# More weight slots over the last keys, earlier releases of the late slots, and two norms' weights loaded later, in an eight-core encoder layer

## The chip, the cores and the metric

The kernel runs as one program on all 8 cores of one Trainium2 chip. Every core works on its own 128 of the 1024 tokens and loads nearly all of the weights itself; the cores exchange nothing. The time is device microseconds of the slowest core. Cores 0 to 3 are one die, 4 to 7 the other.

## The reference

One layer of a bidirectional encoder, in float32, with sequence length 1024 and width 1024:

```python
h = rmsnorm(x, g_mix)
u = h @ w_in                                   # [fourier | q | k | v], 4096 columns
y_f = fourier_mix(u_f) @ w_fourier_out         # 2-D DFT over positions and 128 channels
y_a = diff_attention(q, k, v, lam, slopes, subln_g, lambda_init) @ w_attn_out   # 8 heads
gates = sigmoid(h @ w_branch_gate + b_branch_gate)
x = x + (gates[0] * y_f + gates[1] * y_a) @ w_o
h2 = rmsnorm(x, g_ffn)
x = x + (silu(h2 @ w_ffn_gate) * (h2 @ w_ffn_up)) @ w_ffn_down      # 2816 wide
h3 = rmsnorm(x, g_ple)
x = x + sigmoid(h3 @ w_ple_gate) * (p @ w_ple_proj)
return rmsnorm(x, g_final)
```

## The kernel before, in words

Every float32 product is made of three passes over rounded halves: `hi*hi`, `hi*lo` and `lo*hi`. The weights come as a stream of 148 chunks of 128 x 1024 float32 (512 KB each), in the order of use. A chunk goes through three steps. SyncE issues its DMA into a raw slot (`w_raw`). ScalarE casts it into one of 6 `w_hi` buffers. VectorE subtracts, `w_lo = w_raw - w_hi`, in place over the raw slot. Then TensorE uses both, and at the end of the chunk it increments `chunk_done`, which releases the slots. Chunks are called by their index here, 0 to 147.

The order of the program is written out by hand in `schedule()`, a list of steps such as `("FG", 5, 1)`; each engine walks through this list and does its part of each step. The names: `Q`, `K`, `V` products of queries, keys, values; `U`, `UT`, `CH`, `F` the Fourier branch; `AT` and `QT` transposes; `G` branch gates; `S` scores of a head, `T` transposes of its probabilities, `PV` its values; `A` attention output; `mT` transposes of the merged rows; `O` the product with `w_o`; `FG`, `FU`, `gT`, `D` gate, up, transposes and down product of the feed-forward block; `PP`, `PG` the last gated product. Six feed-forward blocks follow each other; the last is half as wide.

Two tables, `HIGHS` for ScalarE and `LOWS` for VectorE, say for every step how many chunks must be cast or subtracted by then: one number for a point ahead of the step's own work, further ones for later points in it. The engine makes the missing chunks there. Both engines run in order, so a cast whose chunk has not landed holds back everything behind it.

SyncE's queue is one list too. There are 10 raw slots (`RAW_SLOTS`) from the start and 6 more (`MORE_SLOTS`) from chunk `WIDER` = 60 on, in memory that attention has used. The first `SCORE_SLOTS` = 2 of these are loaded when all scores are done (`score_done`, 16 counts), the other four when the last piece of the last pair's values is done (`V`, 3, 3). Ahead of chunk 60 the queue issues `x_own`, `gain_ffn`, `p_raw`, `gain_ple` and `gain_final`, at `score_done` as well. A later chunk waits until the slot that it takes has been released, with 16 slots that is the chunk 16 places earlier.

Of the kernel before, what the change touches and what calls it, by code (L numbers as in the profile page):

```python
# [17 lines left out]
P = 128  # L18
SEQ = 1024
D = 1024  # L20
# [5 lines left out]
HEADS = 8  # L26
HD = 64
PAIRS = HEADS // 2
# [8 lines left out]
RAW_SLOTS = 10  # L37
HI_SLOTS = 6

SCORE_SLOTS = 2  # L40
WARMING = 18
MORE_SLOTS = 6
# [179 lines left out]
def ready_for(done):  # L222
# [10 lines left out]
    "turned": (2, 2, 2, 2, 2, 2, 2, 2), "squares": (2, 4, 4, 4, 4, 4, 4, 4), "roots": (5, 6, 7, 8, 8),  # L233
# [39 lines left out]
LOWS = {  # L273
    "turned": (2, 2, 2, 2, 2, 2, 2, 4), "folds": (4, 4, 5), "roots": (5, 5, 5, 7, 9), ("Q", 0, 0): (9, 10),
# [42 lines left out]


# [1349 lines left out]
```

## Time and profile before

| | us |
|---|---|
| median of 3 runs | 447.76 |
| lowest and highest of them | 446.71, 463.15 |
| the profiled execution, whole | 450.24 |
| its span on the slowest core, core 2 | 448.1 |
| the spans of cores 0 to 7 | 443.4, 442.1, 448.1, 442.5, 443.2, 446.9, 439.0, 445.0 |
| core 2: TensorE busy | 429.2 (96%) |
| core 2: VectorE busy, ScalarE busy | 318.8 (71%), 259.1 (58%) |
| core 2: DMA | 91.98 MB, mean 205 GB/s |

The profiled execution takes 2.1 us more than its span. The spans of the cores differ by 9 us although all do the same work. All times in the trace count from the first instruction of that core. The busy time of TensorE is that of its matmuls, whose ends are modelled and overlap.

### The profile page before, as it was taken

The page shows a single profiled execution, that of the slowest core. Times are in us where ns is not written, and L with a number is a line of the kernel's source. Part 1 is how long each engine was busy: PE and PEld are TensorE (multiplying, and loading weights), DVE is VectorE, ACT ScalarE, POOL GpSimd, SP SyncE. Part 2 cuts the span into 40 slices and gives each one's busy share as a digit, 9 for nine tenths or more (in the row PEclk, how much of TensorE's full clock was granted, in tenths as well). Part 3 has the DMA queues.
Part 4 walks back from the last instruction along what each step waited for, and adds up shares of the span by engine and source line. Part 5 has one row for each costly group of instructions (what it writes and reads, how often), then busy time and mean ns, then how long its engine had stood idle before and what let it go on. Part 6 is the DMA issues. An engine that isn't in the chain of part 4 may idle for free.

```text
span 448.1 us, 6452 instructions; the slowest of 8 cores (439.0 to 448.1 us)
## 1 busy us (share of the span) xinstructions
PE 429.2 (96%) x2418; PEld 366.7 (82%) x2418; DVE 318.8 (71%) x434; ACT 259.1 (58%) x362; POOL 20.9 (5%) x48
## 2 busy tenths in 40 slices
PE   7799998999999999999999999998999999998893
PEld 5589886898678899988998799986778888887783
DVE  3647799989785564247452387378999988978894
ACT  4577467758745225133522354277689876877692
POOL 0005000010000000000000000020000000000021
PEclk9899999999999999999999999999999999999898
DMA  7999639998991010210103114579999999999941
GB/s 220 311 332 321 213 128 298 312 326 252 321 301 65 1 49 1 94 48 6 42 1 94 48 47 102 195 233 310 340 343 328 306 338 345 313 318 342 343 177 47
DMA packets 26669, 91.98 MB, mean 205 GB/s; under 512 B 3472, under 2 KB 4496, under 8 KB 26640
## 3 DMA queue, kind: packets, MB, share of 16 engines
q1 hardware_dynamic: 26640, 91.58, 63.0%
q8 instruction: 20, 0.33, 0.3%
q14 instruction: 9, 0.07, 0.0%
HBM read 91.04 MB, written 0.52 MB: 204 GB/s over the span
## 4 chain that ended last, share of the span: by engine, by line
PE 79%; DMA 9%; DVE 6%; ACT 2%; issue 1%; POOL 1%; SPq 0%; POOLq 0%; ACTq 0%; DVEq 0%
PE banks L1267 70%; DMA w_raw<-in_stream_dram 6%; PE banks L1464 3%; PE banks L1291 3%; DMA x_raw<-in_x_turned_dram 3%; PE banks L1436 2%; DVE w_lo L957 1%; DVE v L1031 1%; DVE k_scaled L1019 1%; DVE x_tile L975 1%; DVE probs L1157 1%; DVE folded_lo L957 1%; ACT w_hi L780 0%; POOL o_rstd L711 0%; DVE probs L1115 0%
## 5 line engine op out<-in xcount | busy, mean ns | idle before, releaser
L957 DVE TENSOR_TENSOR w_lo<-w_raw,w_hi 128x1024 fp32r<-128x1024 f32 (+2 forms) x150 | 174.0, 1203 | 11.5 <-ACT w_hi L780 10.0
L780 ACT CAST w_hi<-w_raw 128x1024 fp32r<-128x1024 f32 x146 | 148.4, 1050 | 34.1 <-DMA w_raw<-in_stream_dram 17.4
L1267 PE MATMUL banks<-w_hi,h_hi 128*128 128x256 f32 (+1 forms) x304 | 92.1, 303 | 0.5 <-DVE w_lo L957 0.5
L1267 PE MATMUL banks<-w_hi,h_lo 128*128 128x256 f32 (+1 forms) x304 | 91.3, 300 | 0.0
L1267 PE MATMUL banks<-w_lo,h_hi 128*128 128x256 f32 (+1 forms) x304 | 91.2, 300 | 0.0
L1267 PEld LDWEIGHTS banks<-w_hi,h_hi 128*128 128x128 f32 x304 | 58.1, 191 | 3.3 <-issue 1.0
L1267 PEld LDWEIGHTS banks<-w_hi,h_lo 128*128 128x128 f32 x304 | 58.1, 191 | 2.0
L1267 PEld LDWEIGHTS banks<-w_lo,h_hi 128*128 128x128 f32 x304 | 58.1, 191 | 1.9
L1267 PE MATMUL banks<-h_hi,w_hi 128*128 128x512 f32 x128 | 51.4, 402 | 3.6 <-DVE h_lo L970 2.6
L1267 PE MATMUL banks<-h_hi,w_lo 128*128 128x512 f32 x128 | 50.4, 394 | 0.0
L1267 PE MATMUL banks<-h_lo,w_hi 128*128 128x512 f32 x128 | 50.4, 394 | 0.0
L1267 PE MATMUL banks<-w_hi,x1t_hi 128*128 128x512 f32 (+1 forms) x96 | 36.4, 379 | 0.0
L1267 PE MATMUL banks<-w_hi,x1t_lo 128*128 128x512 f32 (+1 forms) x96 | 35.8, 372 | 0.0
L1267 PE MATMUL banks<-w_lo,x1t_hi 128*128 128x512 f32 (+1 forms) x96 | 35.7, 371 | 0.0
L881 ACT ACTIVATE probs<-probs,neg_max 128x1024 f32<-128x1024 f32 x16 | 18.4, 1153 | 25.0 <-DVE neg_max L1161 24.0
L1267 PEld LDWEIGHTS banks<-h_hi,w_hi 128*128 128x128 f32 x128 | 24.4, 191 | 9.7 <-DVE h_lo L970 3.0
L808 ACT CAST k_hi<-k_scaled 128x512 fp32r<-128x512 f32 x16 | 9.7, 622 | 33.4 <-DVE k_scaled L1019 33.4
L1019 DVE TENSOR_TENSOR k_scaled<-banks,root_row 128x512 f32<-128x512 f32 x16 | 10.8, 686 | 25.1 <-PE banks L1267 25.1
L1267 PEld LDWEIGHTS banks<-h_hi,w_lo 128*128 128x128 f32 x128 | 24.3, 190 | 5.3
L1267 PEld LDWEIGHTS banks<-h_lo,w_hi 128*128 128x128 f32 x128 | 24.5, 191 | 4.6
L1267 PEld LDWEIGHTS banks<-w_hi,x1t_hi 128*128 128x128 f32 x96 | 18.1, 188 | 3.2 <-issue 0.2
L1267 PEld LDWEIGHTS banks<-w_hi,x1t_lo 128*128 128x128 f32 x96 | 18.1, 188 | 3.2
(211 smaller groups left out, 674.1 us busy)
## 6 DMA issues: line engine op xcount, KB each, us to landing
w_raw<-in_stream_dram SPq DMA_DIRECT2D x148, 512.0 KB, 10.1
x_tile<-in_x_pairs_dram SPq DMA_DIRECT2D x8, 512.0 KB, 13.6
x_raw<-in_x_turned_dram SPq DMA_DIRECT2D x7, 512.0 KB, 14.1
x_first<-in_x_first_dram SPq DMA_DIRECT2D x1, 516.0 KB, 4.8
gain_mix<-in_g_mix_dram SPq DMA_DIRECT2D x1, 512.0 KB, 17.1
gate_f<-in_b_branch_gate_dram SPq DMA_DIRECT2D x1, 512.0 KB, 5.1
distance<-const_distance_dram SPq DMA_DIRECT2D x1, 512.0 KB, 5.2
gate_a<-in_b_branch_gate_dram SPq DMA_DIRECT2D x1, 512.0 KB, 10.4
```

The lines of the kernel that those rows point to most:

```text
L780: nc.scalar.copy(w_hi_buf[HI_SLOT[i]][:], w_raw[SLOT[i]][:]).then_inc(w_hi, 1)
L808: nc.scalar.copy(k_hi[c % 2][:, half(n)], k_scaled[c % 2][:, half(n)]).then_inc(k_his, 1)
L881: nc.scalar.activation(probs[i][:], probs[i][:], ACT.Exp, bias=neg_max[:, col], scale=2.0 ** -(c + 1), accum_out=exp_sum[:, col]).then_inc ...
L957: return nc.vector.tensor_tensor(dst, src, hi.bitcast(F32), ALU.subtract)
L975: nc.vector.scalar_tensor_tensor(x_tiles[2 * j][:], x_tiles[2 * j + 1][:], ratio[:, j:j + 1], x_tiles[2 * j][:], ALU.mult, ALU.add).then_i ...
L1019: nc.vector.tensor_tensor(k_scaled[c % 2][:, half(n)], src, root_row[:, half(n)], ALU.mult)\
L1031: ins = nc.vector.scalar_tensor_tensor(v2[:, t, 1, :], turn_bank(TURN[s])[:, 2 * P * i:2 * P * (i + 1)], root_of(t), v2[:, t, 0, :].bitcas ...
L1157: nc.vector.tensor_tensor_reduce(probs[i][:], banks[:, 2 * i:2 * i + 2, :].rearrange("p b n -> p (b n)"), distance[:], 1.0, -3.0e38, ALU.a ...
L1267: ins = nc.tensor.matmul(out_ap, a, b, start=first and q == 0, stop=last and q == 2)
L1291: ins = nc.tensor.transpose(bank(out_bank, f * P, (f + 1) * P), src[:, f * P:(f + 1) * P], ident)
L1436: ins = nc.tensor.matmul(bank(2 * i + n), q[rows, c, :], keys_of[rows, half(n)], start=m == 0, stop=m == 2)
L1464: ins = nc.tensor.matmul(dst, w, v, start=k == q == 0, stop=k == TT - 1 and q == 1)
```

## The change

It has four parts.

- **Three more slots.** `SCORE_SLOTS` goes from 2 to 5 and `MORE_SLOTS` from 6 to 9. The new slots lie over `distance` (176 K) and over the keys of the odd heads (136 K and 140 K). The five now wait for `score_done` and for `biased`, 16 counts, which VectorE sends when it has read the last scores with `distance`.
- **Earlier releases.** The four late slots lie over tokens 2 to 5 of `h_hi` (8 K to 20 K). Two of them now wait for the second piece of the last values (`V`, 3, 1) and two for the third (`V`, 3, 2), instead of the fourth.
- **The two norms' weights later.** `gain_ple` and `gain_final` move to 52 K and 56 K, over `gated_a` and `merged`, and are issued behind the second `mT` with a semaphore of their own, `gains_in`. The output `y` moves from 176 K to 24 K.
- **New tables.** `HIGHS` and `LOWS` are written anew. Many entries differ by 1 to 3.

```diff
-SCORE_SLOTS = 2
+SCORE_SLOTS = 5
 WARMING = 18
-MORE_SLOTS = 6
+MORE_SLOTS = 9
...
-    ("Q", 0, 0): (10, 10), ("AT", 0): (10, 10), ("AT", 1): (10, 10), ("Q", 0, 1): (10, 10), ("U", 0, 0): (10, 12),
+    ("Q", 0, 0): (6, 6), ("AT", 0): (9, 9), ("AT", 1): (9, 9), ("Q", 0, 1): (10, 10), ("U", 0, 0): (10, 10),
...
-        raw_at = [RAW + 4 * K * r for r in range(RAW_SLOTS)] + [n * K for n in (184, 200, 8, 12, 16, 20)]
+        raw_at = [RAW + 4 * K * r for r in range(RAW_SLOTS)] + [n * K for n in (184, 200, 176, 136, 140, 8, 12, 16, 20)]
...
-        gain_ple = place("gain_ple", 136 * K, [P, D])
-        gain_final = place("gain_final", 140 * K, [P, D])
+        gain_ple = place("gain_ple", 52 * K, [P, D])
+        gain_final = place("gain_final", 56 * K, [P, D])
...
-        y = place("y", 176 * K, [P, D])
+        y = place("y", 24 * K, [P, D])
...
                 if WIDER <= j < WIDER + SCORE_SLOTS:
 
                     sp.wait_ge(score_done, 2 * HEADS)
+                    sp.wait_ge(biased, 2 * HEADS)
                 elif WIDER <= j < WIDER + MORE_SLOTS:
 
-                    sp.wait_ge(chunk_done, USED["V", PAIRS - 1, 3])
+                    dead = (j - WIDER - SCORE_SLOTS) // 2
+                    sp.wait_ge(*product_done(("V", PAIRS - 1, 1 + dead)))
...
+                if j == loaded_until(("mT", 1)):
+
+                    sp.wait_ge(st_done, ST_AT["mT", 1] + 1)
+                    sp.dma_start(gain_ple[:], g_ple.to_broadcast([P, D])).then_inc(gains_in, 16)
+                    sp.dma_start(gain_final[:], g_final.rearrange("(a d) -> a d", a=1).to_broadcast([P, D]))\
+                        .then_inc(gains_in, 16)
                 load_chunk(j)
...
-                    sp.dma_start(gain_ple[:], g_ple.to_broadcast([P, D])).then_inc(late_in, 16)
-                    sp.dma_start(gain_final[:], g_final.rearrange("(a d) -> a d", a=1).to_broadcast([P, D]))\
-                        .then_inc(late_in, 16)
...
-                    dve.wait_ge(late_in, 80)
+                    dve.wait_ge(late_in, 48)
...
+                    dve.wait_ge(gains_in, 32)
```

SyncE's queue where the extra slots come in, before. The names are the tiles with their buffer number (`w_raw10` is the first extra slot) and a running number; in brackets stand the semaphores waited for.

```order
L691 DMA x_own_186<-in_x_mine_dram 128x1024 [waits score_done]
L692 DMA gain_ffn_187<-in_g_ffn_dram 128x1024
L693 DMA p_raw_190<-in_p_dram 128x256
L694 DMA gain_ple_188<-in_g_ple_dram 128x1024
L695 DMA gain_final_189<-in_g_final_dram 128x1024
L631 DMA w_raw10_67<-in_stream_dram 128x1024 [waits score_done]
L631 DMA w_raw11_68<-in_stream_dram 128x1024 [waits score_done]
L631 DMA w_raw12_69<-in_stream_dram 128x1024 [waits chunk_done]
L631 DMA w_raw13_70<-in_stream_dram 128x1024 [waits chunk_done]
L631 DMA w_raw14_71<-in_stream_dram 128x1024 [waits chunk_done]
L631 DMA w_raw15_72<-in_stream_dram 128x1024 [waits chunk_done]
L631 DMA w_raw6_63<-in_stream_dram 128x1024 [waits chunk_done]
```

The same place after the change.

```order
L699 DMA x_own_192<-in_x_mine_dram 128x1024 [waits score_done]
L700 DMA gain_ffn_193<-in_g_ffn_dram 128x1024
L701 DMA p_raw_196<-in_p_dram 128x256
L633 DMA w_raw10_67<-in_stream_dram 128x1024 [waits biased,score_done]
L633 DMA w_raw11_68<-in_stream_dram 128x1024 [waits biased,score_done]
L633 DMA w_raw12_69<-in_stream_dram 128x1024 [waits biased,score_done]
L633 DMA w_raw13_70<-in_stream_dram 128x1024 [waits biased,score_done]
L633 DMA w_raw14_71<-in_stream_dram 128x1024 [waits biased,score_done]
L633 DMA w_raw15_72<-in_stream_dram 128x1024 [waits v_part]
L633 DMA w_raw16_73<-in_stream_dram 128x1024 [waits v_part]
L633 DMA w_raw17_74<-in_stream_dram 128x1024 [waits v_part]
L633 DMA w_raw18_75<-in_stream_dram 128x1024 [waits v_part]
```

Five chunks instead of two come right behind the scores, and the two gains have left; they now stand 16 chunks further down, ahead of chunk 85.

VectorE in the steps `AT`, `Q` 0, `U` 0 and `QT` 0, before: `w_lo9` is chunk 9, and the next `w_lo0`, `w_lo1`, `w_lo4`, `w_lo5` are the chunks 10 to 13.

```order
L957 TENSOR_TENSOR w_lo9_82<-w_raw9_66,w_hi5_56 128x1024
L957 TENSOR_TENSOR at_lo_127<-banks,at_hi_126 128x512 x2
L1019 TENSOR_TENSOR k_scaled1_141<-banks,root_row_124 128x512 x2
L1040 SCALAR_TENSOR_TENSOR q_nat_117<-banks,turned_root_161,packed_153 128x512
L957 TENSOR_TENSOR k_lo0_142<-k_scaled0_140,k_hi0_138 128x512 x2
L957 TENSOR_TENSOR w_lo0_73<-w_raw0_57,w_hi0_51 128x1024
L957 TENSOR_TENSOR w_lo1_74<-w_raw1_58,w_hi1_52 128x1024
L957 TENSOR_TENSOR w_lo4_77<-w_raw4_61,w_hi4_55 128x1024
L957 TENSOR_TENSOR w_lo5_78<-w_raw5_62,w_hi5_56 128x1024
L957 TENSOR_TENSOR q_lo_151<-banks,q_hi_150 128x512
```

VectorE at the same steps after the change.

```order
L962 TENSOR_TENSOR at_lo_133<-banks,at_hi_132 128x512 x2
L962 TENSOR_TENSOR w_lo9_85<-w_raw9_66,w_hi5_56 128x1024
L1024 TENSOR_TENSOR k_scaled1_147<-banks,root_row_130 128x512 x2
L1045 SCALAR_TENSOR_TENSOR q_nat_123<-banks,turned_root_167,packed_159 128x512
L962 TENSOR_TENSOR k_lo0_148<-k_scaled0_146,k_hi0_144 128x512 x2
L962 TENSOR_TENSOR w_lo0_76<-w_raw0_57,w_hi0_51 128x1024
L962 TENSOR_TENSOR q_lo_157<-banks,q_hi_156 128x512
L962 TENSOR_TENSOR w_lo1_77<-w_raw1_58,w_hi1_52 128x1024
L962 TENSOR_TENSOR w_lo4_80<-w_raw4_61,w_hi4_55 128x1024
L962 TENSOR_TENSOR w_lo5_81<-w_raw5_62,w_hi5_56 128x1024
```

Chunk 9 has moved behind `at_lo`, and `q_lo` from behind chunk 13 to behind chunk 10.

## Rows read from the trace of the kernel before

**Rows 1.** The page, busy tenths in 40 slices of 11.2 us, core 2

```profile
PE   7799998999999999999999999998999999998893
...
DMA  7999639998991010210103114579999999999941
```

**Rows 2.** Stretches, core 2: length, busy PE, PEld, DVE, ACT, POOL, PEclk, DMA share, GB/s

```profile
273.00:277.00 4.00, 4.00 (x35) 3.93 (x34) 3.97 (x6) 1.00 (x1) 0.00 (x0) 1.00 0.50 122
277.00:288.00 11.00, 11.00 (x94) 11.00 (x93) 6.02 (x14) 4.96 (x11) 0.00 (x0) 1.00 0.84 257
288.00:292.00 4.00, 4.00 (x33) 3.87 (x32) 0.00 (x0) 1.57 (x3) 0.00 (x0) 1.00 0.00 0
292.00:300.00 8.00, 8.00 (x57) 7.36 (x56) 6.12 (x9) 5.83 (x10) 1.22 (x2) 1.00 0.75 230
...
331.00:395.00 64.00, 64.00 (x292) 53.01 (x291) 58.97 (x56) 52.26 (x57) 0.74 (x2) 1.00 1.01 325
...
417.00:421.00 4.00, 4.00 (x13) 3.11 (x12) 3.76 (x4) 3.11 (x5) 0.00 (x0) 0.57 1.03 363
```

**Rows 3.** The chain that ended last, core 2: start us, us, what

```profile
273.73 11.52 PE banks L1267 x96
...
379.25 15.01 PE banks L1267 x66
...
394.27 18.92 DMA w_raw<-in_stream_dram
...
414.16 0.47 ACT silu L933
...
415.88 4.36 PE banks L1267 x12
```

**Rows 4.** TensorE, core 2: timeline row with idle time before it, and waits

```profile
415.88 0.50 PE L1267 MATMUL banks<-w_hi,gt_hi 128*128 128x512 f32 x1 [2.65 <-DVE gt_lo L957]
...
PE banks L1267 <- DVE h_lo L970: 2.6, 1, 2.6
```

**Rows 5.** TensorE's waits (total, times, longest): core 5 two rows, core 6 one

```profile
PE banks L1267 <- DVE gt_lo L957: 3.1, 1, 3.1
PE banks L1267 <- DVE w_lo L957: 2.5, 3, 1.0
...
PE banks L1267 <- DVE gt_lo L957: 0.9, 1, 0.9
```

**Rows 6.** SyncE's queue in order of time, core 2, 273 to 296 us

```profile
273.20 0.33 SPq L691 DMA_DIRECT2D x_own<-in_x_mine_dram  x1
...
276.81 2.21 SPq L631 DMA_DIRECT2D w_raw<-in_stream_dram  x2
...
291.47 4.27 SPq L631 DMA_DIRECT2D w_raw<-in_stream_dram  x7
```

**Rows 7.** VectorE in order of time, core 2: end of the last `biased` instruction

```profile
277.08 0.08 DVE L1157 DVE_READ_ACCUMULATOR2_ANT row_max<- 128x1 f32 x1
```

**Rows 8.** `w_raw` on core 2: issues in 181 to 270, 300 to 331, 385 to 395 us

```profile
DMA to landing us min/median/max: 3.1/3.2/4.3
...
DMA to landing us min/median/max: 9.0/9.7/11.7
...
DMA to landing us min/median/max: 17.7/18.2/18.9
```

**Rows 9.** TensorE in order of time, core 2, 65.9 to 72.3 us

```profile
67.77 0.47 PE L1267 MATMUL banks<-w_hi,at_hi 128*128 128x512 f32 x1 [0.52 <-issue]
...
72.00 0.47 PE L1267 MATMUL banks<-w_hi,at_hi 128*128 128x512 f32 x1 [0.81 <-DVE w_lo L957]
```

**Rows 10.** VectorE in order of time, core 1, 38 to 80 us

```profile
67.19 4.62 DVE L957 TENSOR_TENSOR w_lo<-w_raw,w_hi 128x1024 fp32r<-128x1024 f32 x4
71.73 0.67 DVE L957 TENSOR_TENSOR q_lo<-banks,q_hi 128x512 fp32r<-128x512 f32 x1
```

**Rows 11.** The page's costliest groups, core 2: busy, mean ns of one, idle before

```profile
L957 DVE TENSOR_TENSOR w_lo<-w_raw,w_hi 128x1024 fp32r<-128x1024 f32 (+2 forms) x150 | 174.0, 1203 | 11.5 <-ACT w_hi L780 10.0
```

More of the change, by code:

```diff
@@ L232 @@
 HIGHS = {
-    "turned": (2, 2, 2, 2, 2, 2, 2, 2), "squares": (2, 4, 4, 4, 4, 4, 4, 4), "roots": (5, 6, 7, 8, 8),
[34 rows of a table removed]
+    "turned": (2, 2, 2, 2, 2, 2, 2, 2), "squares": (3, 4, 4, 4, 4, 4, 4, 4), "roots": (5, 5, 5, 6, 6),
[34 rows of a table added]
     ("FG", 5, 1): (135, 135), ("gT", 4): (135, 135), ("FU", 5, 0): (135, 135), ("FU", 5, 1): (135, 135),
[3 rows of a table removed]
[3 rows of a table added]
     ("PG", 2, 0): (148, 148)}
 LOWS = {
-    "turned": (2, 2, 2, 2, 2, 2, 2, 4), "folds": (4, 4, 5), "roots": (5, 5, 5, 7, 9), ("Q", 0, 0): (9, 10),
[6 rows of a table removed]
+    "turned": (2, 2, 2, 2, 2, 2, 2, 4), "folds": (4, 4, 5), "roots": (5, 5, 5, 6, 6), ("Q", 0, 0): (6, 6),
[6 rows of a table added]
     ("S", 1): (41, 41, 41, 41), ("T", 0, 1): (41, 41), ("G", 2, 1): (41, 41), ("K", 2, 0): (41, 41, 41),
[2 rows of a table removed]
[2 rows of a table added]
     ("PV", 1): (44, 44), ("OS", 1): (44, 44), ("K", 3, 1): (44, 44, 44), ("ON", 1): (44, 44),
     ("V", 1, 0): (44, 44), ("T", 2, 0): (44, 44), ("S", 3): (44, 44, 44, 44), ("T", 2, 1): (44, 44),
[2 rows of a table removed]
[2 rows of a table added]
     ("ON", 2): (46, 46), ("T", 3, 1): (46, 46), ("K", 5, 0): (46, 46, 46), ("S", 4): (46, 48, 48, 48),
@@ L488, in encoder_layer @@
         lam_in, sub_in = sem("lam_in"), sem("sub_in")
-        distance_ld, chan_ld, late_in = sem("distance_ld"), sem("chan_ld"), sem("late_in")
+        distance_ld, chan_ld, late_in, gains_in = sem("distance_ld"), sem("chan_ld"), sem("late_in"), sem("gains_in")
         bias_in = [sem(f"bias_in{n}") for n in range(2)]
@@ L1489, in _ @@
                     elif kind == "pT":
-                        pe.wait_ge(late_in, 80)
+                        pe.wait_ge(late_in, 48)
                         pe.wait_ge(t_los, len(T_AT))
```

138 rows, old and new, of tables (HIGHS, LOWS) are left out of this document.

## The prediction

> **What bounds the kernel now.** I read the page's slices first. TensorE's digit is 9 in nearly every slice, and the DMA digit is 9 only at the start, up to the first attention heads, and again from about 290 us to 430 us [rows 1]. So TensorE sets the pace, and the question is where its few idle microseconds lie. Where it works it is fed back to back: 66 matmuls of 512 columns take 15.01 us in the chain, 227 ns each [rows 3]; a chunk of weights is six of them, 1.36 us, and with the transposes between the blocks about 1.40 us. A faster supply can't shorten that, it can only close gaps.
>
> The second view is the table of stretches. A chunk is 524,288 bytes. From 331 to 395 us the DMA engines are full (share 1.01) at 325 GB/s, so a chunk takes them 1.61 us while TensorE uses one up in 1.40 us [rows 2]. The stream therefore falls behind by 0.2 us per chunk. The time from issue to landing shows the debt: median 9.7 us around 300 to 331 us and 18.2 us around 385 to 395 us, against 3.2 us in the quiet attention phase [rows 8]. Before that phase of debt there is unused transfer time: 122 GB/s in 273 to 277, 257 in 277 to 288, nothing in 288 to 292, 230 in 292 to 300 [rows 2]. That is 0.49 + 2.83 + 0 + 1.84 = 5.16 MB in 27 us where 8.78 MB would have fitted at 325 GB/s: 3.62 MB or 11.1 us of transfer time left unused.
>
> The third view is the chain. It leaves TensorE at 394.27 us for 18.92 us of `w_raw` DMA, comes back over the silu of ScalarE at 414.16, and TensorE resumes at 415.88 [rows 3]. ScalarE runs in order: the last gate's silu and the cast `gt_hi` stand behind the cast of the chunk with index 134, which lands at 413.2 us. TensorE waits 2.65 us for `gt_lo` there [rows 4]. Just behind this gap the granted clock is 0.57 over 417 to 421 us, which is the 1.2 GHz level for most of that stretch [rows 2]: (1 - 0.57) x 4.0 = 1.72 us more. Together the late stream costs the slowest core, core 2, 2.65 + 1.72 = 4.37 us. Core 5 loses 3.1 us on the same wait, core 6 only 0.9 us [rows 5].
>
> **The change part by part.** *Three more slots over the last scores, four late slots released earlier.* SyncE's queue issues `x_own` at 273.20 us, when the last scores are done; today it issues two chunks at 277 and then stands until 291.47 us for the last values piece [rows 6]. Now five chunks wait in addition for the last `biased`, whose instruction ends at 277.1 us [rows 7], so they are issued from about 277.2 instead of 276.8: 0.4 us later, under transfers of `x_own` and `gain_ffn` that are still moving, cost nothing. The next two chunks wait for the second values piece, which ends halfway through the 11.52 us from 273.73, so at 279.5 us, and the two after them for the third, 285.2 us [rows 3]; both were at 291.5. The work queued is 1.18 MB (`x_own`, `gain_ffn`, `p_raw`) and nine chunks, 5.9 MB: 18 us at 325 GB/s, enough from about 275 to 293 us, and at 291.5 the ordinary slots begin to come free. So the stretches from 277 on fill up. The slow first 4 us stay as they are: 4 - 0.49/0.325 = 2.5 us of the 11.1 us is not recovered. That leaves 11.1 - 2.5 = 8.6 us. The two norms' weights leave this stretch, 1.05 MB or 3.2 us, which chunks now use: 8.6 + 3.2 = 11.8 us of lead for the stream. About 1.2 us of it is lost again around 301 to 306 us, where the DMA has caught up with the slots and each chunk waits for one to be released: I take 10.6 us at the chunk with index 84.
>
> *The two norms' weights, issued behind the second `mT`.* They go ahead of the chunk with index 85, at about 319 us, take their 3.2 us of full DMA and push every later chunk back by it: 10.6 - 3.2 = 7.4 us of lead left. SyncE waits there for `st_done`, but the transposes of the second `mT` come before the step that releases the slot of chunk 85, so nothing queued behind it waits longer. Their readers are far off: `gain_ple` is first read at the end of the last `D`, over 90 us later. VectorE's wait for 48 instead of 80 on `late_in` was never late, so it is worth nothing.
>
> *What the lead is worth.* The gap at 413.2 us is 2.65 us, and every link of it (cast, silu, `gt_hi`, `gt_lo`) hangs on the landing, so a lead of 2.65 us or more closes it. With 7.4 us there are 4.7 us to spare. What is late next is then VectorE. In 331 to 395 us it is busy 58.97 of 64 us [rows 2], and its part for one chunk is 1.20 us against 1.40 us of TensorE [rows 11]. It keeps up, as it did for the 64 us without a TensorE gap. I take the gap and the half clock behind it as gone: -4.37 us. The bounds are -1.0 (only part is closed, below) and -5.8 (core 5's kind of execution, 3.1 + 1.0 + 1.7 us, where 1.0 is core 5's longest wait for `w_lo`, at 397 us) [rows 5].
>
> One rule of the Trainium skill bears on this. Its page HBM Reference, section Specifications (TRN2), gives about 358 GB/s per core when both cores of a pair stream. By that figure a chunk would take 1.46 us, nearly TensorE's 1.40, the debt over the roughly 50 chunks before the gap would be 3 us instead of 10, and there would be hardly a gap to win; the change would come out at about no gain. The trace disagrees: 325 GB/s with the engines full [rows 2].
>
> *The two tables.* They move casts (`HIGHS`) and subtractions (`LOWS`) by a few places. Most moves lie in attention, where the chunks are ready 15 us or more before use, or shift by one instruction: nothing. The one place without slack is around 55 to 75 us, where VectorE is busy without a break and TensorE waits 0.81 us for `w_lo` before 72.00 us [rows 9]. VectorE's total work ahead of that chunk (index 10) is the same in both orders, so that wait stays, and the 0.52 us just before may shrink into it: zero. But `q_lo` now stands between the chunks with indices 10 and 11. On core 1 four subtractions run from 67.19 and `q_lo` takes 0.67 us after them [rows 10]. In the new order the second chunk is ready at 67.19 + 1.15 + 0.65 + 1.15 = 70.2 us instead of 69.5. TensorE starts the first at 68.6 us and needs the second 1.36 us later, at 70.0: +0.25 us. For the whole retabling I keep -0.5 (core 2's ScalarE cast ahead of `v`, which the new order drops) to +1.5 (a few such places in a row).
>
> **The sum.** Against the profiled execution, 450.24 us with a span of 448.1: 450.24 - 2.65 - 1.72 + 0.25 = 446.1 us. The slowest core should stay core 2: its other loss is 2.6 us at the start [rows 4], which the change does not touch, and core 5 would stand at 446.9 - 5.8 = 441.1. Against the median of 447.76 us it is 447.76 - 4.1 = **443.6 us**, 0.9% less.
>
> **The rivals.** *A, another engine takes the place of the DMA.* Once the data are there, ScalarE's and VectorE's orders decide. VectorE is busy 92% from 331 to 395 us [rows 2], and near the end it has the two additions, the two gains and `x2t_lo` besides the chunks. If it delays the last blocks by half of what is won, and the half clock still follows, the gain is 2 us: 445.8 us. For it speaks that core 6, whose stream was least late, still waits 0.9 us for `gt_lo` [rows 5]. Against it: there too the cast of a chunk landing late stands ahead of `gt_hi`.
>
> *B, slower: the norms' weights cost more than the slots give.* The place is chunk 85, the price 3.2 us of lag on every later chunk, and it decides when the slots' lead is under 3.2 us at that point. That would need the late slots to stay empty, for instance because releases at 277 to 285 us don't reach an idle DMA. The gap at 413 us would then grow to about 5.9 us: 447.76 + 3.2 = 451.0 us. Against it stands the empty stretch of 288 to 292 us [rows 2].
>
> *C, it doesn't do what it says on the median.* The new tables lose in the first 130 us what is won late. To come out at 447.3 us they would have to lose 3.9 us there, more than twice my upper value for them; it would take several places like the one above, each with TensorE waiting.
>
> *D, more:* the lead also closes core 5's kind of waits and the early order gains 0.5 us: 447.76 - 6.3 = 441.5 us.
>
> **How the numbers follow.** Forecast 0.68, A 0.15, B 0.04, C 0.05, D 0.08. Leaving out B and the tail of C and of D, the range is 441.0 to 447.5 us; it takes in -5.8 with -0.5, and -1.0 with some of the +1.5. A difference of about 2% either way (438.8 and 456.7 us) is what a measurement of this kernel tells from no change. The forecast, A, C and D are all within it, and B too: faster 0.05, same 0.92, slower 0.03, the ends for a mishap outside the list.
>
> **What would show it.** In the profile after: no stretch without DMA between 277 and 300 us; the landing time at about 385 to 395 us well under 18 us; ScalarE hardly waiting for `w_raw` after 395 us; no wait for `gt_lo` over 1 us on any core and a granted clock of 1.00 until TensorE's last matmul, which on a core like core 2 comes near 437 instead of 441 us. The forecast is wrong if TensorE still stops near 410 us with the chunks landed in time (A), or if the gain is there late and is lost before 130 us (C).

## The result and the profile after

The changed kernel takes 444.78 us in the median of 9 runs (lowest 443.12), the kernel before 448.40 us on the same chip (lowest 446.71). The ratio is 0.9914, with a 95% interval of 0.9893 to 0.9935: a gain of 0.9%, real, and within the 2% band. The forecast was 443.6 us against 447.76, a ratio of 0.991. The profiled execution took 446.01 us with a span of 443.9 us on core 4. In some executions, of the kernel before too, cores of one die or of both ran at a lower clock (0.81) for part of the time: these executions are left out of every ratio, and of three profiles below only cores and stretches that this did not touch are read.

The page, core 4, TensorE's and the DMA's busy tenths and the granted clock, which answers to [rows 1]:

```profile
PE   7999898999999999999999999999999999999893
...
PEclk9999999999999999999999999999999999999997
DMA  7999479998991010310002114998999999999921
```

Before, the DMA line read 1 0 3 1 1 4 5 7 9 in front of its block of nines. Now it reads 2 1 1 4 9 9 8: the ramp is steeper and the block begins two slices earlier. The clock digit is 9 up to the last slice.

Core 2 again in the stretches of [rows 2]. In this execution it issues `x_own` at 268.90 instead of 273.20 us, so each stretch is 4.3 us earlier on the clock. That puts the first four at the same place in the program; in the last two the work is up to 3 us further on, since the waits in between are shorter or gone. The 4.3 us themselves are not the change's: on core 2 the kernel before had a wait of 2.6 us for `h_lo` at 18.4 us [rows 4] and half a clock around it, and this execution had neither; the first row below shows that half clock, before the change, and the others are after it. Columns: length, busy PE, PEld, DVE, ACT, POOL, PEclk, DMA share, GB/s.

```profile
17.90:21.30 3.40, 2.92 (x7) 2.34 (x8) 3.40 (x4) 2.67 (x3) 0.00 (x0) 0.50 1.00 348
...
268.70:272.70 4.00, 4.00 (x35) 3.93 (x34) 3.96 (x6) 1.27 (x2) 0.00 (x0) 1.00 0.60 198
272.70:283.70 11.00, 11.00 (x94) 11.00 (x93) 5.99 (x14) 6.05 (x12) 0.00 (x0) 1.00 0.96 272
283.70:287.70 4.00, 4.00 (x33) 3.87 (x32) 0.26 (x1) 1.57 (x3) 0.00 (x0) 1.00 1.01 324
287.70:295.70 8.00, 8.00 (x57) 7.36 (x56) 6.89 (x9) 4.88 (x9) 2.08 (x2) 1.00 1.01 321
326.70:390.70 64.00, 63.83 (x287) 52.38 (x286) 58.80 (x57) 51.65 (x57) 2.52 (x2) 1.00 0.99 335
412.70:416.70 4.00, 4.00 (x19) 3.32 (x18) 3.90 (x5) 2.44 (x3) 0.00 (x0) 1.00 1.02 355
```

The stretch of 4 us that had moved nothing now moves 324 GB/s. Over the 27 us the sum is 0.79 + 2.99 + 1.30 + 2.57 = 7.65 MB, against 5.16 MB. The last row is about the place of the half clock: 1.00 where [rows 2] had 0.57. SyncE's queue on core 2 shows where the bytes come from, against [rows 6]:

```profile
268.90 0.33 SPq L699 DMA_DIRECT2D x_own<-in_x_mine_dram  x1
...
273.11 21.26 SPq L633 DMA_DIRECT2D w_raw<-in_stream_dram  x14
```

From 273.11 us on the queue issues 14 chunks in 21 us with nothing else between them, where it had issued two and then stood until 291.47. The landing time at the place of the third row in [rows 8], core 2, issues in 381 to 391 us:

```profile
DMA to landing us min/median/max: 17.4/18.3/19.0
```

It has not fallen, though the waits have. On core 2 no wait for `gt_lo` is left. The worst core is now core 4, TensorE's waits (total, times, longest), for [rows 5]:

```profile
PE banks L1273 <- DVE w_lo L962: 3.8, 6, 1.6
PE banks L1273 <- DVE gt_lo L962: 1.7, 2, 1.0
...
PE banks L1297 <- DVE o_nat L1184: 0.5, 1, 0.5
```

Before, the eight cores had waited 0.9 to 3.5 us in all for `gt_lo`; after, four have no such wait, and cores 0, 3, 4 and 6 have 0.9, 1.2, 1.7 and 0.25 us. Ahead of TensorE's tail the clock had been halved for 3.4 us on three cores (0, 2, 5); after, on none. And two places at which the new tables act, TensorE on core 2, for [rows 9] and for the wait near 300 us:

```profile
68.25 0.47 PE L1273 MATMUL banks<-w_hi,at_hi 128*128 128x512 f32 x1 [1.63 <-DVE w_lo L962]
...
299.07 0.66 PE L1297 MATMUL banks<-packed,o_nat 128*128 128x128 f32 x4 [0.48 <-DVE o_nat L1184]
```

The same instruction of the kernel before:

```profile
303.97 0.66 PE L1291 MATMUL banks<-packed,o_nat 128*128 128x128 f32 x4 [1.08 <-DVE o_nat L1179]
```

The first place now costs 1.63 us and a gap of 0.1 us, where it was 0.52 + 0.81: about 0.4 us lost. The second gives 0.6 us back on all eight cores.

### The profile page after: what moved, and what is told of

Read it like the earlier page. It is cut to its first block, busy times and chain, and to the rows that moved or that the text cites. A ratio compares the mean times of both kernels' runs of the same rounds, so it can differ in the third digit from the quotient of the medians.

```text
span 443.9 us, 6459 instructions; the slowest of 8 cores (438.0 to 443.9 us)
## 1 busy us (share of the span) xinstructions
PE 426.0 (96%) x2418; PEld 363.8 (82%) x2418; DVE 318.9 (72%) x434; ACT 258.0 (58%) x362; POOL 25.1 (6%) x48
## 4 chain that ended last, share of the span: by engine, by line
PE 69%; DMA 11%; DVE 10%; ACT 4%; issue 2%; POOL 1%; SPq 1%; POOLq 0%; ACTq 0%; DVEq 0%
PE banks L1273 60%; DMA w_raw<-in_stream_dram 5%; DVE w_lo L962 4%; DMA x_raw<-in_x_turned_dram 3%; DMA x_tile<-in_x_pairs_dram 3%; PE banks L1470 3%; PE banks L1297 3%; PE banks L1442 3%; ACT w_hi L785 1%; DVE folded_lo L962 1%; SPq L636 1%; POOL shifted L714 1%; DVE h_lo L975 1%; DVE k_scaled L1024 1%; DVE v L1036 1%
## 5 line engine op out<-in xcount | busy, mean ns | idle before, releaser
L886 ACT ACTIVATE probs<-probs,neg_max 128x1024 f32<-128x1024 f32 x16 | 18.4, 1153 | 24.8 <-DVE neg_max L1166 23.8
L1024 DVE TENSOR_TENSOR k_scaled<-banks,root_row 128x512 f32<-128x512 f32 x16 | 10.8, 686 | 22.3 <-PE banks L1273 22.3
L1036 DVE SCALAR_TENSOR_TENSOR v<-banks,turned_root,v 128x256 fp32r<-128x256 f32 x8 | 3.9, 482 | 23.5 <-ACT v L821 23.5
## 6 DMA issues: line engine op xcount, KB each, us to landing
x_raw<-in_x_turned_dram SPq DMA_DIRECT2D x7, 512.0 KB, 12.5
gain_mix<-in_g_mix_dram SPq DMA_DIRECT2D x1, 512.0 KB, 18.4
```

Of the source, the lines that this page charges most:

```text
L886: nc.scalar.activation(probs[i][:], probs[i][:], ACT.Exp, bias=neg_max[:, col], scale=2.0 ** -(c + 1), accum_out=exp_sum[:, col]).then_inc ...
L1024: nc.vector.tensor_tensor(k_scaled[c % 2][:, half(n)], src, root_row[:, half(n)], ALU.mult)\
L1036: ins = nc.vector.scalar_tensor_tensor(v2[:, t, 1, :], turn_bank(TURN[s])[:, 2 * P * i:2 * P * (i + 1)], root_of(t), v2[:, t, 0, :].bitcas ...
```

## The measure used below: how early the data are

For each chunk I take the time at which TensorE finishes the chunk before it, less the time at which the chunk lands, both from the trace. Cast and subtraction need about 2.3 us of that (1.05 + 1.2 us). Mean over eight cores, in us (releases alone: cores 2 to 7):

| kernel | chunk 72 | 84 | 85 | 100 | 130 | ratio to before |
|---|---|---|---|---|---|---|
| before | 14.6 | 12.9 | 13.3 | 10.0 | 4.0 | 1 |
| slots alone | 19.2 | 17.7 | 13.5 | 10.6 | 5.2 | 1.000 |
| releases alone | 19.5 | 10.3 | 10.5 | 8.2 | 4.8 | 1.002 |
| the change | 25.0 | 19.8 | 15.9 | 13.2 | 7.2 | 0.991 |
| the change, old tables | 26.1 | 19.6 | 15.9 | 14.0 | 8.2 | 0.993 |
| 7 slots, norms' weights early | 21.5 | 17.1 | 17.4 | 14.4 | 8.5 | 0.993 |
| norms' weights at the end | 24.9 | 20.2 | 20.7 | 17.7 | 11.8 | 0.991, 0.993 |
| three more loads | 25.0 | 20.1 | 9.1 | 6.2 | 6.2 | 1.011 |

Two things about reading it. A wait of TensorE delays every later use and so raises all the numbers behind it. With three more loads the lowest value is not at chunk 130 but near 118, where it is 3.3 us (6.2 before, 8.9 for the change), just ahead of waits of 2.0 to 3.6 us. And in releases alone the norms' weights already stand ahead of chunk 82, so its columns 84 and 85 are both behind them; at chunk 79 it has 16.7 us against 14.1 before on the same cores.

The smallest value of a core tells whether it waits. I took it over the chunks 100 to 141, on 92 cores of twelve executions, with those of more loads left out. TensorE waited for `gt_lo` on every core with 6.14 us or less, and on none with 6.2 us or more, but for one wait of 0.25 us. So the limit in these traces is 6.2 us, well above the 2.3 us of cast and subtraction. A likely reason, not tested, is that the two engines have a fixed order of their own in between.

## The experiments

Three theories stood against each other. L: chunks that land earlier close the gap. T: the new tables do it. O: the order on ScalarE was the fault, and late data only its trigger.

**The tables alone.** The kernel before with both new tables and nothing else.

> The kernel before with the two new tables alone, slots and norms' weights as before. The changed kernel had a ratio of 0.991 to the one before. Theory L (lead of the stream): the gain comes from data that land earlier, so the tables alone give about nothing: ratio 0.998 to 1.003, that is 447 to 450 us against 448.4, TensorE still waits 2 to 3 us for gt_lo near 410 us on most cores, the wait for w_lo at 67 us is 1.6 us instead of 0.8 with the 0.5 us issue gap before it gone. Theory T (tables): the new order of casts and subtractions brings the gain: ratio 0.991 to 0.994 and no wait for gt_lo over 1 us.

Measured: ratio 1.000 (0.9977 to 1.0024). TensorE on core 0 still waits for `gt_lo`, twice:

```profile
PE banks L1267 <- DVE w_lo L957: 4.1, 4, 1.6
PE banks L1267 <- DVE gt_lo L957: 2.0, 2, 1.4
...
PE banks L1291 <- DVE o_nat L1179: 0.5, 1, 0.5
```

T falls. The size of the waits missed the expectation somewhat: 0 to 2.2 us per core instead of 2 to 3, with 0.5 to 1.6 us more near 396 us on four of the cores. The tables spread the lateness over two places and don't remove it. They bring the `o_nat` wait of 0.5 us and the `w_lo` wait of 1.6 us with them, which nearly cancel.

**Slots, releases and norms' weights alone.** The changed kernel with both old tables.

> The changed kernel with the two old tables: slots, releases and the place of the norms' weights are the new ones. Theory L: nearly the whole gain is there, ratio 0.989 to 0.993, wait for gt_lo under 1 us on all cores, wait for w_lo near 70 us back at 0.8 us with 0.5 us of issue gap before it, wait for o_nat near 298 us perhaps back at 1.1 us. Theory T: ratio 0.998 to 1.002, with waits for gt_lo of 2 us and more, since the cast of the chunk with index 134 again stands ahead of the silu.

Measured: ratio 0.9930 (0.9899 to 0.9961), nearly all of the gain. Six cores have no wait for `gt_lo`; core 7 has 1.5 us, and core 4 still has this, against the "under 1 us" of the expectation:

```profile
PE banks L1273 <- DVE w_lo L962: 3.3, 3, 1.5
PE banks L1273 <- DVE gt_lo L962: 1.6, 2, 1.4
PE banks L1297 <- DVE o_nat L1184: 1.1, 1, 1.1
```

**The order alone.** The kernel before with silu and `gt_hi` moved ahead of three casts. The first pair of lines is from `HIGHS`, the second from `LOWS`.

```diff
-("FG", 5, 1): (135, 135), ("gT", 4): (135, 135), ("FU", 5, 0): (135, 135)
+("FG", 5, 1): (132, 132), ("gT", 4): (132, 132), ("FU", 5, 0): (134, 135)
-("gT", 4): (134, 135)
+("gT", 4): (132, 134)
```

> The kernel before with four table entries changed, so that ScalarE makes silu and gt_hi in the last gate block behind the cast of the chunk with index 131 instead of 134, and VectorE gt_lo behind 131 instead of 133. The data land as late as before. Theory L says that the late data themselves set the end: without the wait for gt_lo TensorE comes to the last down product about 2.6 us earlier, needs its chunks 134 to 137 at 416.0, 416.7, 417.4 and 418.1 us on core 2, and the chunk 136 landed at 416.7 and 137 at 417.9, so with 2.2 us for cast and subtraction it waits some 2 us for w_lo there: ratio 0.996 to 1.000. The rival, theory O (the order was the fault, the debt of the DMA only its trigger): the gap goes and little takes its place, ratio 0.990 to 0.994, as the whole change.

Measured: ratio 1.0003 (0.9968 to 1.0039). TensorE on core 5:

```profile
412.75 0.44 PE L1291 MATMUL banks<-packed,gu 128*128 128x128 f32 x2 [0.72 <-DVE gu L1236]
...
415.35 0.50 PE L1267 MATMUL banks<-w_hi,gt_hi 128*128 128x512 f32 x1 [0.77 <-DVE gt_lo L957]
```

The single gap has become two, 1.5 us in sum, at the next places where VectorE stands behind a late chunk (`gu`, the second `gt_lo`). I had expected them at `w_lo` of the last down product. The interval leaves out the 0.990 to 0.994 that O asked for. It speaks against O, with a reserve: my edit left the chunk with index 135 ahead of `gu`, so an order that frees every one of these places was not tried.

**Releases alone, slots alone.** The first has 6 more slots instead of 9, and the early releases. The second has 9, and the old release. Both keep the new tables and the norms' weights behind the second `mT`.

```diff
-SCORE_SLOTS = 5
-MORE_SLOTS = 9
+SCORE_SLOTS = 2
+MORE_SLOTS = 6
```

```diff
-                    sp.wait_ge(*product_done(("V", PAIRS - 1, 1 + dead)))
+                    sp.wait_ge(chunk_done, USED["V", PAIRS - 1, 3])
```

> The changed kernel with 6 instead of 9 more slots (2 instead of 5 over the scores): the earlier releases, the later norms' weights and the new tables stay. By 291 us six chunks are issued instead of two before and nine in the changed kernel: four chunks or 6.4 us of transfers ahead of before, of which the norms' weights take back 3.2 us at the chunk with index about 82, and with 16 slots the next issue again waits for a release. Theory L: a part of the gain, waits for gt_lo of 1 to 2.5 us near 410 us, ratio 0.994 to 0.998. If the releases alone carry the change: 0.990 to 0.993. If the slots carry it: 0.998 to 1.003.

> The changed kernel with nine more slots, but the four late ones released as before, with the last piece of the last values. Without the early releases the same number of bytes is issued by 291 us less four chunks: 1.18 MB and five chunks (2.6 MB), against nine chunks. The queue holds 19 slots afterwards. Theory L: it lies between the version with releases alone (1.002) and the changed kernel (0.991), with 1 to 2.5 us of waits for gt_lo: ratio 0.994 to 1.000. If the number of slots is all that matters: as the changed kernel, 0.989 to 0.993.

Measured: releases alone 1.0021 (0.9979 to 1.0063), slots alone 1.0001 (0.9983 to 1.0020). I had expected a part of the gain from each, 0.994 to 0.998 and 0.994 to 1.000, and this missed: with the norms' weights at their new place, neither gives anything that can be measured, and both together give 0.9%. In each, one of the two holes stays open. The stretches below are shifted to the same places in the program as those of [rows 2], by 2.3 us (slots alone) and 4.6 us (releases alone). Slots alone, core 2, where the queue waits for the last values piece:

```profile
285.70:289.70 4.00, 4.00 (x33) 3.87 (x32) 0.28 (x1) 1.56 (x3) 0.00 (x0) 1.00 0.00 0
289.70:297.70 8.00, 8.00 (x56) 7.36 (x55) 6.89 (x9) 4.89 (x9) 2.08 (x2) 1.00 0.74 234
```

Releases alone, core 2, where 16 slots are used up and each issue waits for a release:

```profile
283.40:287.40 4.00, 4.00 (x32) 3.88 (x32) 0.29 (x1) 1.54 (x3) 0.00 (x0) 1.00 0.73 277
287.40:295.40 8.00, 8.00 (x56) 7.36 (x55) 6.90 (x9) 4.91 (x9) 2.08 (x2) 1.00 0.70 226
292.00:300.00 8.00, 7.51 (x44) 6.26 (x42) 6.22 (x9) 4.40 (x10) 3.30 (x4) 1.00 0.63 193
```

The one still has 4 us in which nothing moves, as before the change; the other moves 277 GB/s there, but 226 and then 193 GB/s behind it. The norms' weights then take what was won: at chunk 100 the slots alone are 0.6 us ahead of the kernel before, the releases alone 1.8 us behind it. What either part gives with the norms' weights at their old place was not run.

**More loads at the place of the norms' weights.** Six and three loads more of 512 KB, of `g_ffn` into dead memory, which nothing reads.

```diff
                         .then_inc(gains_in, 16)
+                    for tile in spare:
+                        sp.dma_start(tile[:], g_ffn.to_broadcast([P, D])).then_inc(spare_in, 16)
                 load_chunk(j)
```

> The changed kernel with six more loads of 512 KB (3.1 MB) into dead memory right behind the two norms' weights, ahead of the chunk with index 85; nothing reads them. At 1.61 us each they push the stream back by 9.7 us. Prediction's step: a lead of 7.4 us was left there, of which 2.65 was needed, so the stream is then 2.3 us later than in the kernel before: the wait for gt_lo comes back at about 5 us on core 2 and the half clock behind it, ratio 1.003 to 1.008 to the kernel before, 450 to 452 us. Theory T: the tables keep the gain, ratio 0.991 to 0.994. If the lead was larger than I say, the ratio stays under 1.

> The changed kernel with three more loads of 512 KB (1.6 MB, 4.8 us of full DMA) into dead memory behind the two norms' weights; nothing reads them. With six such loads TensorE first stood still at 342 us for 3.9 to 4.7 us (six of the eight cores), so of their 9.7 us some 5.4 us were spare at that point. Theory L with the spare of my prediction (4.7 us at 413 us): hardly any wait, ratio 0.990 to 0.994. Theory E (the debt goes on growing to the end of the stream, and four cores of the changed kernel still wait up to 1.75 us for gt_lo there, so nothing is spare at 413 us): no wait at 342 us, but 3 to 6 us of waits for w_lo and gt_lo between 400 and 420 us, ratio 1.000 to 1.010.

Measured with six: the cores with a mean granted clock of 0.98 or more took 452.7 us in the mean of all 8 runs, against 442.1 us for the kernel before: 11 us more where I had expected 2 to 4. There is no ratio for it. Measured with three: ratio 1.0111 (1.0059 to 1.0163), just above the 1.000 to 1.010 of theory E. The three loads took 15.9 - 9.1 = 6.8 us from the stream at chunk 85. With 7.4 us of lead there, as in the prediction, it would still be 0.6 us ahead of the kernel before; it is 13.3 - 9.1 = 4.2 us behind. So nothing like 4.7 us was spare. TensorE on core 5 with three:

```profile
404.48 0.76 PE L1278 MATMUL banks<-w_hi,x1t_hi 128*128 128x512 f32 x1 [3.56 <-DVE w_lo L967]
```

and on core 0 with six, followed by that core's stretches (columns as above):

```profile
346.45 0.77 PE L1278 MATMUL banks<-w_hi,x1t_hi 128*128 128x512 f32 x1 [3.94 <-DVE w_lo L967]
```

```profile
322.00:342.00 20.00, 19.83 (x92) 15.91 (x91) 16.33 (x18) 13.53 (x17) 2.53 (x2) 1.00 1.00 174
345.00:352.00 7.00, 5.55 (x14) 4.37 (x15) 5.16 (x5) 5.78 (x8) 0.00 (x0) 0.52 0.99 337
```

Two things are to be seen. The first row has full DMA engines (share 1.00) and 174 GB/s, while the extra loads go through. In the version of the seven slots (below), which has only chunks there, the same stretch of core 0 reads:

```profile
322.00:342.00 20.00, 19.83 (x91) 15.94 (x91) 18.80 (x20) 17.62 (x22) 2.54 (x2) 1.00 1.00 332
```

And with six loads, behind the gap of 3.94 us, the clock is 0.52 for 7 us.

**The norms' weights at the end of the stream.**

```diff
-                if j == loaded_until(("mT", 1)):
+                if j == FIRST["PP", 0, 0]:
                     sp.wait_ge(st_done, ST_AT["mT", 1] + 1)
                     sp.dma_start(gain_ple[:], g_ple.to_broadcast([P, D])).then_inc(gains_in, 16)
...
+            sp.dma_start(gain_final[:], g_final.rearrange("(a d) -> a d", a=1).to_broadcast([P, D]))\
+                .then_inc(final_in, 16)
```

The last two lines stand behind the last chunk.

> The changed kernel with the norms' weights moved once more: gain_ple is issued ahead of the chunk with index 138, gain_final behind the last chunk, each with a semaphore of its own. So the chunks 85 to 137 land up to 3.2 us earlier. Theory E (nothing spare at 413 us): the waits for gt_lo that are left, 0.93, 1.24, 1.75 and 0.25 us on cores 0, 3, 4 and 6, go to nearly nothing, ratio 0.986 to 0.990 to the kernel before, against 0.991 of the changed kernel. Theory L with 4.7 us spare: no difference to the changed kernel, 0.990 to 0.993. Against both: a new wait for the chunks 138 and 139 or for gain_ple near 418 us, ratio over 0.992.

Measured: ratio 0.9906 (0.9873 to 0.9938). A second version of it has, besides, the old entries up to the second `UT` in both tables:

> As the kernel with the norms' weights at the end of the stream, and in both tables the entries up to the second UT are the old ones, the rest the new ones. The old ones cost 0.5 us of issue gap and 0.8 us of w_lo wait near 65 us, the new ones 1.6 and 0.1 us; the wait for o_nat near 298 us (0.48 us with the new tables, 1.08 with the old) should stay at 0.48. So 0.3 to 0.4 us less than that kernel: ratio 0.985 to 0.989.

Measured: 0.9911 (0.9877 to 0.9945); the 0.3 us can't be told from nothing at this width. Both ratios lie above what I had expected, 0.986 to 0.990 and 0.985 to 0.989, though their intervals reach into these ranges. In both, no core waits for `gt_lo` at all, and the chunk 130 is there 11.8 us ahead of its use. The landing time on core 2, issues in 381 to 391 us, has fallen as well:

```profile
DMA to landing us min/median/max: 13.5/14.4/15.5
```

**Side by side on one chip.** The slots alone above came from this chip too. The changed kernel again, the norms' weights at the end, and a version with 7 more slots whose norms' weights stand ahead of them as they did before the change.

```diff
-SCORE_SLOTS = 5
-MORE_SLOTS = 9
+SCORE_SLOTS = 3
+MORE_SLOTS = 7
...
-        gain_ple = place("gain_ple", 52 * K, [P, D])
+        gain_ple = place("gain_ple", 136 * K, [P, D])
```

> The changed kernel once more, so that it stands on the same chip beside the other three. Ratio 0.989 to 0.994 to the kernel before, and between 0 and 2 us of waits for gt_lo near 410 us, another amount on each core.

> The version with gain_ple ahead of the chunk with index 138 and gain_final behind the last chunk, on the same chip as the changed kernel. Theory E: it is faster than the changed kernel by the waits for gt_lo that the slowest core has left, 1 to 2 us of 445: a ratio 0.002 to 0.005 lower. The rival: those waits lie on cores that are not the slowest by the time it counts, difference under 0.001.

> The changed kernel with two slots fewer (7 more instead of 9), whose memory holds the norms' weights, which are issued ahead of the extra slots as before the change. Up to 291 us the same bytes are queued, 5.9 MB, with 1.05 MB of norms' weights in place of two chunks, and nothing stands ahead of the chunk with index 85. Theory L (only bytes ahead of the last blocks count): two chunks less of lead, 3.2 us of norms' weights less of lag, so the same as the changed kernel, ratio 0.989 to 0.994. Theory S (slots in flight count, since each issue waits for a release): two slots fewer leave the DMA idle between releases around 295 to 310 us as with 16 slots, ratio 0.997 to 1.003.

Measured: the changed kernel 0.9927 (0.9904 to 0.9950), the norms' weights at the end 0.9933 (0.9910 to 0.9956), seven slots 0.9925 (0.9901 to 0.9948). All three are the same: the rival's case for the norms' weights at the end, and theory L for the seven slots. The changed kernel still waits for `gt_lo` on cores 1, 3 and 5, at most 1.20 us at once; the other two never. What makes their slowest core is something else, here core 5 of the second, TensorE's waits and the stretch behind them:

```profile
PE banks L1275 <- DVE w_lo L963: 3.9, 4, 1.9
PE banks L1275 <- DVE h_lo L976: 2.5, 1, 2.5
```

```profile
19.00:22.40 3.40, 3.40 (x9) 2.62 (x9) 3.39 (x4) 2.42 (x3) 0.00 (x0) 0.51 1.01 322
```

This core lost its time in the first 23 us, by two waits of 1.9 and 2.5 us for data at the start and half a clock for 3.4 us, and ended at 443.2 us beside 437.4 to 439.4 us for the seven others. No version here beats the changed kernel beyond what can be measured. The one with seven slots reaches the same time with two slots fewer and the norms' weights at their old place in the queue, and of its eight spans, 437.6 to 439.4 us, none stands out.

## Why the prediction came out

**The bound and the gap: right.** TensorE sets the pace, the late stream cost it the gap at `gt_lo` and the half clock behind it, and earlier data close it. The tables alone (1.000) and the rest alone (0.993) tell this from the other reading, that the tables do the work. On core 2 both losses, 4.37 us, are gone. Its span fell by more, from 448.1 to 439.1 us, but 4.3 us of that are the start that it drew.

**The lead: the step that missed.** I had 10.6 us at chunk 84, 3.2 us for the norms' weights, 7.4 us left, of which 4.7 to spare. The table above says 19.8 - 12.9 = 6.9 us at chunk 84 and 15.9 - 13.3 = 2.6 us at chunk 85. Two terms were mis-sized: the lead ahead of chunk 84, and the price of the norms' weights.

- The lead ahead of chunk 84 was 6.9, not 10.6 us. The bytes came as forecast: 2.5 MB more in the 27 us and 1.05 MB of norms' weights less among them, 3.5 MB or 10.9 us for the stream (forecast 11.8). But in the next 31 us the 19 slots are full, and the DMA moves what is released: 300 GB/s at a share of 0.95 on core 2 after, 330 at 1.00 before. That is 0.93 MB or 2.9 us given back, where I had put 1.2. It leaves 8.0 us on core 2, where the trace has 19.5 - 12.5 = 7.0 us; the last 1 us I can't place.
- The norms' weights cost more than their bytes. Between the landings of chunks 84 and 85 lie 5.8 us in the mean over the cores, and 1.3 us in the version that has them elsewhere: 4.5 us for two loads, not 3.2. With six more, 22.3 - 1.3 = 21.0 us for eight, 2.6 us each. The price differs by core, and it goes with who is left waiting. The two landings lie 7.0, 7.5 and 7.5 us apart on cores 0, 3 and 4, which are the three that kept waits for `gt_lo` of 0.9 us and more, and 4.1 to 5.6 us on the others. In the second execution cores 1, 3 and 5 have the most, 7.5, 6.6 and 6.4 us, and again they are the ones that wait. Core 4, the slowest, had 13.1 us at chunk 85 before and has 13.2 after: no lead at all.

So the spare was near nothing, and it shows twice. Four cores kept waits of up to 1.7 us in all, at smallest values of 4.6 to 6.2 us, and three more loads already turn the gain into a loss of 1.1%. The result held because 2.6 to 3.2 us of lead in the mean was just what a gap of 2.65 us asks for, and that is luck: a third of the forecast 7.4 us was left.

**The sum: right in size.** 446.01 us against a forecast of 446.1 for the profiled execution. That is closer than its terms, and luck as well. The slowest core is core 4 and not core 2, whose TensorE ends at 432.2 us and not near 437; and the tables' term was +0.25 where the places say +0.4 at 68 us and -0.6 at 299 us. The second of these I had put among the moves that cost nothing.

**The checks.** No stretch without DMA between 277 and 300 us: right. Clock at 1.00 to TensorE's last matmuls: right on all cores. No wait for `gt_lo` over 1 us: 1.0 on core 4, but 1.2 us in the second execution, a near miss. "Landing time well under 18 us": wrong, 18.3 us. That was a bad check. With 19 slots a chunk is issued earlier into a longer queue, and it lands earlier although its landing takes about as long: on core 2 the chunk 130 was issued 21.1 us ahead of its use before and 25.1 us after, and landed 18.3 and 16.8 us later. What counts is landing against use, 4.0 against 7.2 us at chunk 130. ScalarE hardly waiting for `w_raw` after 395 us: right on core 2, where this wait fell from 7.0 to 2.3 us, wrong on core 4, the slowest, where it is 7.0 us.

**The rivals.** A (another engine takes over) did not come. VectorE is busy 58.80 of 64 us and no core waits for it near the end once the data are early enough. Neither did C, as the tables alone cost nothing (1.000), nor D. B was given 4% and named the right danger. Its break-even, the price of the norms' weights against the slots' lead, stood at 4.5 against 6.9 us, nearer than the 3.2 against 10.6 that I had. Slots alone and releases alone are B in small: each won its few us up to the norms' weights (17.7 against 12.9 at chunk 84, 16.7 against 14.1 at chunk 79) and lost them there.

**The rate of a chunk.** With full engines the stream moves 335 GB/s after and 325 before, each over 64 us. In the kernel before the stream lost 13.3 - 4.0 = 9.3 us on TensorE over the 45 chunks from 85 to 130, 0.21 us each, as the prediction had it. The page HBM Reference of the Trainium skill, Specifications (TRN2), gives about 358 GB/s per core when both cores of a pair stream. The two stretches of 64 us did not reach it, while two of 4 us near the end came to 363 before [rows 2] and 355 after. By the page's figure the estimate was 0.06 us per chunk, against 0.21 measured.

## What to carry to other kernels

Price a load by the time that its kind takes in the trace, not by its bytes: GB/s divided by the DMA share of a stretch tells it. When a stream runs late, measure how early each chunk lands before its use, along the whole stream and on each core. The smallest value, less what the engines in between need (6.2 us here), is the spare, and the landing time alone misleads. Slots and their releases belong together: here more of either filled only its own hole, so try them together before dropping one. Where the time is the slowest of eight cores and each core draws its own start, waits of about 1 us on some cores can go without moving the median.

## What the runs showed of the hardware

- A 4 KB row spread over 128 partitions, 512 KB written, takes the DMA 2.2 to 2.6 us with all eight cores doing it, a chunk of the same size 1.5 to 1.6 us. With engines at a share of 1.00 it was 174 GB/s on core 0 against 331 to 337 GB/s for chunks. The trace of before had a sign of it, 122 GB/s at a share of 0.50 [rows 2], which is 244 at full share. On core 2 the same stretch with six more loads showed 283 GB/s, so it is not the same for every core, and why was not tested.
- A gap of TensorE can cost nearly twice its length. With six more loads, core 0 had the granted clock at 0.52 for 7 us behind its wait of 3.94 us: (1 - 0.52) x 7 = 3.4 us more. Cores 4 to 7 of the same run, with gaps of 3.9 to 4.7 us, had 3.4 to 6.8 us of half clock and then 1.00 again for 58 us. With three more loads, gaps of 2.0 to 3.6 us near 400 us brought six of the eight cores 3.4 to 6.8 us of half clock and then 1.00 again, while the other two, with 2.5 and 2.8 us, had none there. Behind the waits of up to 1.2 us at once in the changed kernel the clock stayed at 1.00.
